# Visiting the experts of a mixture-of-experts layer one of each group in turn

**Trace summary.** The page is one execution under the profiler, slowest core; times in us unless marked ns, Lnnn a source line. Parts: engine busy times, 40 slices in busy tenths (PEclk is TensorE's granted clock), DMA queues, the critical chain, the costliest instruction groups (busy, mean ns, idle before and its releaser), DMA issues. The chain is left out here.

```text
span 1280.6 us, 17192 instructions
## 1 busy us (share of the span) xinstructions
PE 1047.1 (82%) x5929; PEld 706.9 (55%) x5930; DVE 451.2 (35%) x868; ACT 277.0 (22%) x423; POOL 242.3 (19%) x435
## 2 busy tenths in 40 slices
PE   2889989887895789988898289999966889987970
PEld 1789867765453445444574177775544445544540
DVE  3742366525326222222111734431352222222114
ACT  3312356543100111111112321110001111111111
POOL 2120230202000233322222200000001323332222
PEclk9999989888897899999999589999977989999895
DMA  8023302351215499999975713227053999999924
GB/s 218 1 66 96 100 3 66 132 208 55 100 47 214 178 404 402 402 399 389 403 283 158 232 50 99 89 100 288 33 230 131 394 389 398 398 406 400 350 71 197
DMA packets 101387, 274.76 MB, mean 215 GB/s; under 512 B 18570, under 2 KB 57610, under 8 KB 84940
## 3 DMA queue, kind: packets, MB, share of 16 engines
q1 hardware_dynamic: 87804, 252.19, 52.2%
q0 software_dynamic: 9856, 16.94, 3.8%
q10 hardware_dynamic: 3664, 4.76, 1.1%
HBM read 263.75 MB, written 25.03 MB: 226 GB/s over the span
## 5 line engine op out<-in xcount | busy, mean ns | idle before, releaser
L671 PE MATMUL ps<-ring,work 128*64 128x256 f32 (+1 forms) x1984 | 261.7, 393 | 34.9 <-DMA ring<-in_moe_w_down 24.5
L671 PEld LDWEIGHTS ps<-ring,work 128*64 128x64 f32 (+1 forms) x1984 | 168.7, 147 | 111.3 <-issue 50.4
L798 PE MATMUL ps<-hT_r,ring_r 128*128 128x512 f32 x512 | 168.3, 405 | 5.6 <-DVE work_r L1310 3.7
L688 PE MATMUL ps<-ring,work 128*64 128x512 f32 (+1 forms) x496 | 137.3, 628 | 0.7 <-issue 0.5
L1441 DVE TENSOR_TENSOR work<-work,ps 128x256 f32<-128x256 f32 x64 | 27.0, 421 | 302.0 <-ACT work L1057 302.0
L798 PE MATMUL ps<-ring_r,hT_r 128*128 128x256 f32 x640 | 118.5, 287 | 3.9 <-DVE ring_r L1316 3.6
L798 PEld LDWEIGHTS ps<-hT_r,ring_r 128*128 128x128 f32 x512 | 99.4, 194 | 31.4 <-issue 4.8
L1062 ACT ACTIVATE work<-ps 128x1024 f32<-128x1024 f32 x64 | 65.5, 1023 | 206.1 <-PE ps L688 202.9
L1902 POOL DMA_INDIRECT pair_rows<-work,half_now x57 | 58.0, 1017 | 255.3 <-issue 255.3
L657 PE MATMUL ps<-ident,work 128*128 128x128 f32 x512 | 75.3, 292 | 35.3 <-DMA work<-xn_rows,tok_now 29.2
L798 PEld LDWEIGHTS ps<-ring_r,hT_r 128*128 128x128 f32 x640 | 100.9, 194 | 4.5 <-issue 4.3
(11 more groups left out here) (244 smaller groups left out, 1161.4 us busy)
## 6 DMA issues: line engine op xcount, KB each, us to landing
ring<-in_moe_w_gate SPq DMA_DIRECT2D x62, 1024.0 KB, 12.2
ring<-in_moe_w_up SPq DMA_DIRECT2D x62, 1024.0 KB, 14.7
ring<-in_moe_w_down SPq DMA_DIRECT2D x62, 1024.0 KB, 14.0
ring<-in_ab_w_in SPq DMA_DIRECT2D x14, 1024.0 KB, 7.8
ring<-in_c_w_in SPq DMA_DIRECT2D x24, 512.0 KB, 6.2
work<-pair_rows SPq DMA_DIRECT2D x8, 1024.0 KB, 8.0
x_sb<-in_x SPq DMA_DIRECT2D x8, 512.0 KB, 5.5
ring<-in_ab_w_out SPq DMA_DIRECT2D x2, 2048.0 KB, 10.1
```

Of the source, the lines that this page charges most:

```text
L671: mm = pe.matmul(o.rearrange("s (g f) -> s g f", g=2), xt[:, k, 0:SMALL if small else CAP], rhs, start=(k == 0), stop=(k == KT - 1))
L688: mm = pe.matmul(o, ht[:, f * slots:(f + 1) * slots], m[:, f, n * 512:(n + 1) * 512], start=(f == 0), stop=(f == FT - 1))
L798: mm = pe.matmul(out, a, b, start=(k == 0 and n == 0), stop=(k == KT - 1 and n == 2))
```

**Timings so far.**

- median of three runs: 1281.02 us
- span of the profiled execution: 1280.6 us
- TensorE busy: 1047.1 us, 82%
- mean DMA rate over the span: 215 GB/s
- scatters on the small path (L1902), both layers: 57
- scatters on the full path (L1897), both layers: 7
- first SiLU (L1057) of layer 0's experts: starts at 428.83 us
- first weight reload in layer 0's loop: issued at 428.9 us

**Reference program.**

```python
def hier_moe(x, w_rg, b_rg, w_re, b_re, w_gate, w_up, w_down):
    B, S, D = x.shape
    xt = x.reshape(B * S, D)
    g_prob = jax.nn.softmax((xt @ w_rg + b_rg).astype(jnp.float32), axis=-1)
    g_val, g_idx = lax.top_k(g_prob, 1)
    e_logits = (xt @ w_re + b_re).astype(jnp.float32).reshape(-1, N_GROUPS, EXPERTS_PER_GROUP)
    e_sel = jnp.take_along_axis(e_logits, g_idx[:, :, None], axis=1)[:, 0]
    e_val, e_idx = lax.top_k(e_sel, 2)
    e_w = jax.nn.softmax(e_val, axis=-1)
    within = jnp.sum(jax.nn.one_hot(e_idx, EXPERTS_PER_GROUP, dtype=jnp.float32) * e_w[..., None], axis=1)
    gates = (g_val * jax.nn.one_hot(g_idx[:, 0], N_GROUPS, dtype=jnp.float32))[:, :, None] * within[:, None, :]
    y = jnp.zeros_like(xt)
    for g in range(N_GROUPS):
        hg = jax.nn.silu(jnp.einsum('td,edf->tef', xt, w_gate[g])) * jnp.einsum('td,edf->tef', xt, w_up[g])
        y = y + jnp.einsum('tef,efd->td', hg * gates[:, g, :, None], w_down[g])
    return y.reshape(B, S, D)
```

**Change tried.** The position `(i, b)`, round `i` and place `b` in the ring, no longer takes expert `4 * i + b` but expert `i + 8 * b`: place `b` of every round belongs to group `b`. The order of experts is 0, 8, 16, 24, 1, 9, 17, 25, and so on to 7, 15, 23, 31. The last position still has expert 31 and its own buffer. Weights, counts and slot lists are indexed by the expert; all semaphore counts stay by position.

```diff
+        def expert_at(i, b):
+
+            return i + b * EG
+
             def load_expert(layer, i, b, down_free=None):
                 s = (EXPERT_USE[layer] + b) % RING
-                load_matrices(layer, i * RING + b, ring[:, s, :], slot_loaded[s], down_free)
+                load_matrices(layer, expert_at(i, b), ring[:, s, :], slot_loaded[s], down_free)
...
                 def tokens_of(i, b):
-                    return pe.value_load(cnt_i[0:1, layer, bass.ds(i * RING + b, 1)], min_val=0, max_val=S)
+                    return pe.value_load(cnt_i[0:1, layer, bass.ds(expert_at(i, b), 1)], min_val=0, max_val=S)
...
-                def gather_step(e, b):
-
+                def gather_step(i, b):
+
+                    e = expert_at(i, b)
                     pool.tensor_copy(tok_now[:, b:b + 1], slot_tok[:, layer, bass.ds(e, 1)]).then_inc(tok_copied, 1)
-                    pool.wait_ge(tok_copied, base + e + 1)
+                    pool.wait_ge(tok_copied, base + i * RING + b + 1)
...
                     for b in range(RING):
-                        e = i * RING + b
+                        e = expert_at(i, b)
+                        g = base + i * RING + b
                         pool.tensor_copy(half_now[:, b:b + 1], slot_half[:, layer, bass.ds(e, 1)])
                         pool.tensor_copy(pair_now[:, b:b + 1], slot_pair[:, layer, bass.ds(e, 1)]).then_inc(
                             pair_copied, 1)
-                        pool.wait_ge(y_ready, base + e + 1)
-                        pool.wait_ge(pair_copied, base + e + 1)
+                        pool.wait_ge(y_ready, g + 1)
+                        pool.wait_ge(pair_copied, g + 1)
...
                         if not last:
-                            pool.wait_ge(gT_done, base + e + 1)
-                            gather_step(e + XB, b)
+                            pool.wait_ge(gT_done, g + 1)
+                            gather_step(i + 1, b)
```

More of the change, by code:

```diff
@@ L1932, in experts @@
                 for b in range(XB):
-                    gather_step(b, b)
+                    gather_step(0, b)
                 pool.wait_ge(halves_ready, layer + 1)
```

**Effect.** Change in run time: +0.47%.

The changed kernel took 1287.12 us (1286.66 to 1289.05, six runs) against 1281.0 us before in the same session (1280.52 to 1282.25): ratio 1.0047, with a 95% interval of 1.0035 to 1.0058. It is slower by about 6 us, where 1252 us was forecast. The profiled execution spans 1284.8 us.

What follows compares the result with a forecast made beforehand. Weight transfers bound both expert loops until TensorE took over in the last part; spreading full experts would end layer 0 18 us and layer 1 11 us earlier: 1281 - 29 = 1252 us, range 1245 to 1263 us.

Steps and rivals of the forecast that it cites:

- nothing but TensorE and the weight transfers could bind a round: Expert loops: a round was costed only as 33 us of TensorE against 33 us of weight transfers.
- 33 us of TensorE against 33 us of transfers: One round with a full expert: about 3 x 7 + 12 us of TensorE against 4 x 8.3 us of transfers.
- three slots of buffer: Weight ring in both expert loops: three slots should keep the transfers going to the end.
- The end of the transfers: Layer 1's transfers end near 1215.5 us, 237 us after its first SiLU; layer 0's would then land at 666 us.
- The pace of the transfers: Expert loops: 8.3 us of weight transfers per expert, 33 us per round of four, at about 400 GB/s.
- The size of the prize: Ends of both expert loops: layer 0 ends 18 us earlier, layer 1 11 us earlier, together 29 us.
- a tail of small experts: After a layer's last weights land: two small experts, 3.9 + 7 + 4.5 = 15.5 us to the last output copy.
- The mixer between the layers: Between the layers nothing depends on the expert order, so both layers' gains reach the kernel's end.
- strided weights: Weight loads in both loops: strided visits might slow transfers by 7%; the prediction saw nothing in the trace for it.
- the prediction's way to the other side: Both loops: strided weights 7% slower add 17 us per layer, about 1286 us; chance of slower by over 0.2%: 0.03.

**Why the prediction was wrong.**

**The step that failed was that nothing but TensorE and the weight transfers could bind a round. The main cause of the measured slowdown is gathers that arrive late, each behind the scatter of its slot.** The prediction set 33 us of TensorE against 33 us of transfers per round of four experts and trusted three slots of buffer. TensorE's share was right: 33.6 us measured. But there is a third chain, inside one slot. The rows of its next expert are gathered only after the output of its present one has been copied and scattered. In the new order one slot holds a full expert (over 64 tokens) in five rounds of layer 0, and its turns (the transposing of its gathered rows) came 37.0 to 37.3 us apart. One such round was 23.1 us from the turn of the rows to the end of the down product, 5.3 us to the issue of the next gather, 8.8 us to its landing. TensorE stood 3.5 to 4 us ahead of each of these experts, waiting for rows. A slot's weights are loaded again only once TensorE has used it, so the transfers fell behind as well: a down matrix landed 5.4 us after issue (17.3 us before), at 365 to 367 GB/s instead of 389 to 403. The last weights landed 251.0 and 251.2 us after the first SiLU of their layer, against 243.5 and 242.7 us before. With the gather issued ahead of the scatter, and nothing else changed, the new order took 1276.4 us instead of 1287.1 us, and TensorE waited for weights instead of rows. The same edit in the old order made it 4.5 us slower (1284.9 us).

Layer 1 has two full experts only, so this chain is not what held it back in every round. There TensorE waited 27.5 us for rows (14.3 us before), and the two longest waits, 4.1 and 4.6 us, stood ahead of small experts gathered right behind a full scatter (one of 128 rows): those gathers took 9.1 and 9.5 us to land. The earlier gather removed all the waits for rows and brought the loop of layer 1 from 267.3 to 263.6 us (263.5 before). What made the other gathers of layer 1 late is open.

The Trainium skill, in "DMA: Bandwidth & Descriptors", section "Queues, rings and completion order", says that each DMA engine takes turns between the queues it has work for; the trace agrees as far as this: beside the weight traffic the median gather took 6.1 us to land, and one issued at 684.2 us, after the last weights of layer 0, took 4.1 us. No run here shows the turns themselves.

**The end of the transfers was set too early.** The prediction took the drop of the DMA share near 1215.5 us as the landing of layer 1's last weights, 237 us after the first SiLU. The last down matrix in fact landed at 1221.3 us, 242.7 us after, and at 243.5 us in layer 0. The prediction read the mean share of 0.56 over 10 us as transfers that ran for 5.6 us and then stopped. In windows of 1 us the share ran out slowly instead: 0.40 from 1215 us, 0.20 to 0.29 from 1216 to 1219 us, 0.04 from 1221 us. This alone overstated the gain by 6.5 + 5.7 = 12 us, and it could have been read from the issues and landings of the kernel before.

**The pace of the transfers was set too fast.** The prediction gave 8.3 us of transfers per expert and named no row for it. From the landings of the down matrices (the first of layer 0 at 443.1 us, the 23rd at 634.1 us) it is (634.1 - 443.1) / 22 = 8.7 us, or 34.7 us per round: the transfers, not level with TensorE, were a little longer than it. The spacing of the SiLUs does not show this pace, as experts loaded ahead are being used up: over the first 20 of layer 0 it was 7.8 us.

**The size of the prize was too large.** 29 us were forecast. With the long products left out in the old order, which takes away everything the reordering wanted to hide, the kernel took 1273.6 us, 7 us less than before. In layer 0 its loop fell by 9.4 us, where 18 were forecast; layer 1 had other tokens per expert in that run and can't be compared. The new order with the earlier gather won 4 us over the kernel before, and 8.5 us over the old order with the same gather; its gain lay in layer 0 (263.2 us against 270.9), with none in layer 1 (263.6 against 263.5), where 11 were forecast. No run came near 1252 us.

**What was right.** After the last weights land, a tail of small experts takes 15.5 us by the forecast. With the earlier gather it measured 15.6 us in both layers; in the changed kernel 16.2 us in layer 1, and 21.7 us in layer 0, where TensorE was still one expert behind when the last weights landed, after two more late gathers at 660 and 675 us. So the tails of the kernel before, 27.4 and 20.8 us, were shortened, though in layer 0 by half of what was foretold. The mixer between the layers did not move (278.3 us against 278.9). And strided weights were rightly given little weight: with the weights back in the order of memory the last weights of layer 0 landed 251.6 us after the first SiLU, no sooner than 251.0. That the prediction's way to the other side, slower transfers by stride, came to 1286 us, next to the measured 1287.1, is chance.

**The account of the 35 us** between 1252 and 1287: 12 us from the early end of the transfers, 7.5 + 8.5 = 16 us from weights that landed later than before, and 6.2 + 0.7 = 7 us of longer tail. The earlier gather took back 3.5 and 3.3 us of the 16, and nearly all of the 7. So late gathers are shown for 11 us of the 35 by the kernel's time, or 13 us by the sum of the two loops; the other 4.0 and 5.2 us of late landing stayed when no gather was late, and their cause is open.

**What stays open.** In the old order, and in the new one with the earlier gather, the last weights landed between 241 and 248 us after the first SiLU from one variant to the next; this spread of 7 us was not explained, nor was the longer tail of layer 0 that the earlier gather brought in the old order (32.5 us against 27.4). With the full gathers cut to 64 rows the kernel took 1290.0 us and the cut gathers behind a full scatter landed no sooner; small gathers in that place of the changed kernel took 8.4 to 9.5 us as well, which points to the scatter ahead and not to the size. No run moved that scatter alone, and none shows by what mechanism it would delay a gather.

**What to carry to other kernels.**

Before heavy items are spread through a pipelined loop, follow one buffer through a full cycle (consume, copy out, store, refill, next use) with the heavy item in it every time, and compare that chain with the round; busy engines and transfers that fit a round do not show it. When such a chain is the longest, try to issue the refill as soon as the buffer has been read, not behind the store of the result, and measure it: here it won 11 us in one order of experts and cost 4.5 us in the other. And read the end of a stream from the landing of its last transfer, not from where the mean DMA share drops, and its pace from landings, not from a consumer that is still using up what was loaded ahead.

**What the runs showed that was not expected.**

Right behind a scatter of 128 rows the gathers were slow whatever their size: gathers of 128 rows took 8.6 to 8.8 us from issue to landing in layer 0, the same ones cut to 64 rows 8.4 to 9.7 us, and small experts' gathers 8.4 to 9.5 us, where the median gather took 6.1 us. Issuing gathers one position earlier cost the old order 4.5 us, though it removed TensorE's waits for rows. And the waits of 3.5 to 4 us ahead of the full experts cost more than themselves: the granted clock fell to 0.50 (1.2 GHz) for some 3 us behind each, and behind the one that ended at 510.95 us eight transposes took 1.82 us instead of 1.04 us and eight down products 2.89 us instead of 1.94 us.
